# Another order of scores, side matmuls and values in the attention's double step

**Profiler page.** One profiled execution on the slowest core, in us unless ns is written; L12 is line 12 of the kernel. 1 busy time (PEld: TensorE's weight loads), 2 busy tenths in 40 slices (PEclk: granted clock), 3 DMA queues, 4 the chain that ended last, 5 costly groups with the idle time before them and its releaser, 6 DMA issues.

```text
span 3599.5 us, 102686 instructions; the slowest of 8 cores (3569.5 to 3599.5 us)
## 1 busy us (share of the span) xinstructions
PE 3247.5 (90%) x41762; PEld 2031.1 (56%) x41762; DVE 1612.4 (45%) x3809; ACT 3118.7 (87%) x3610; POOL 1662.5 (46%) x2093
## 2 busy tenths in 40 slices
PE   4899999889989998898999999999999999999986
PEld 2455555545555555455566666666666666666653
DVE  3566666565666665673333333333233333333322
ACT  4588888945888889348999999999999999999995
POOL 3666556474655663773334323432343234323412
PEclk9889999988999999999999999999999999999998
DMA  9711212262121223890111011111111111111101
GB/s 260 194 41 49 72 47 50 65 162 72 44 69 47 50 44 88 205 219 20 33 38 41 19 36 36 43 20 33 38 44 19 33 39 44 19 33 39 37 14 36
DMA packets 278457, 224.40 MB, mean 62 GB/s; under 512 B 214768, under 2 KB 231536, under 8 KB 278000
## 3 DMA queue, kind: packets, MB, share of 16 engines
q1 hardware_dynamic: 278000, 217.84, 24.4%
HBM read 113.51 MB, written 52.95 MB: 46 GB/s over the span
## 4 chain that ended last, share of the span: by engine, by line
PE 59%; ACT 17%; DVE 11%; DMA 4%; POOL 4%; issue 4%; SPq 1%; DVEq 0%; POOLq 0%; ACTq 0%
PE ps L947 18%; ACT R L1073 16%; PE ps L968 14%; PE ps L965 11%; PE ps L897 8%; PE ps L903 5%; DVE Osb L1263 3%; DVE svt L1277 2%; DVE R L1308 1%; PE ps L854 1%; ACT th L1085 1%; PE ps L865 1%; POOL sm L625 1%; DMA S<-mix 1%; DMA hsc<-hTq 1%
## 5 line engine op out<-in xcount | busy, mean ns | idle before, releaser
L1073 ACT ACTIVATE R<-ps 128x1024 bf16<-128x1024 f32 x3072 | 2865.2, 1075 | 122.5 <-PE ps L947 118.0
L965 PE MATMUL ps<-VA,R 128*128 128x65 bf16 x12288 | 1415.4, 195 | 107.1 <-DVE Osb L1263 104.8
L968 PE MATMUL ps<-VB,R 128*128 128x129 bf16 x12288 | 1485.0, 221 | 0.0
L965 PEld LDWEIGHTS ps<-VA,R 128*128 128x128 bf16 x12288 | 1055.4, 98 | 633.5 <-issue 548.7
L968 PEld LDWEIGHTS ps<-VB,R 128*128 128x128 bf16 x12288 | 1113.5, 97 | 145.8 <-issue 11.0
L947 PE MATMUL ps<-R,kT 64*128 64x256 bf16 x12288 | 1042.3, 274 | 93.9 <-ACT R L1073 58.3
L622 POOL TENSOR_SCALAR sm<-sm 128x2 f32<-128x2 f32 (+2 forms) x384 | 91.4, 238 | 1443.3 <-DVE dsc L1370 1245.1
L947 PEld LDWEIGHTS ps<-R,kT 64*128 64x128 bf16 x12288 | 440.9, 94 | 389.5 <-issue 214.9
L897 PE MATMUL ps<-W,hTq 128*128 128x512 bf16 x2048 | 618.2, 388 | 15.1 <-DVE svt L1277 8.1
L1263 DVE COPY Osb<-ps 128x388 f32<-128x388 f32 x256 | 143.7, 561 | 993.9 <-PE ps L968 993.9
L1277 DVE COPY svt<-ps 128x512 f32<-128x512 f32 x244 | 168.6, 691 | 524.9 <-PE ps L897 520.9
(11 more groups left out here) (108 smaller groups left out, 2666.2 us busy)
## 6 DMA issues: line engine op xcount, KB each, us to landing
xr<-xs SPq DMA_DIRECT2D x78, 512.0 KB, 6.2
ys<-xr SPq DMA_DIRECT2D x64, 512.0 KB, 3.1
hsc<-hTq SPq DMA_DIRECT2D x64, 256.0 KB, 5.3
hTq<-hsc SPq DMA_DIRECT2D x64, 256.0 KB, 4.7
mix<-xs SPq DMA_DIRECT2D x29, 512.0 KB, 6.0
VB<-wqg SPq DMA_DIRECT2D x16, 512.0 KB, 6.0
R<-xs SPq DMA_DIRECT2D x15, 512.0 KB, 5.8
W<-wkv SPq DMA_DIRECT2D x8, 640.0 KB, 15.3
```

Source lines behind the costliest of these rows:

```text
L965: pe.matmul(ps[:, 3072 + qt * 65:3072 + (qt + 1) * 65], lhsT=e[:, ca:ca + 128], rhs=VA[:, tile, ua, 0:65], start=(kb == 0 and kk == 0 and ...
L968: ins = pe.matmul(ps[:, 3202 + qt * 129:3202 + (qt + 1) * 129], lhsT=e[:, cb:cb + 128], rhs=VB[:, tile, i, 0:129], start=False, stop=(kb = ...
L1073: ins = act.activation(out=E[g % 4], in_=ps[:, sl * 512:sl * 512 + 1024], func=AF.Exp, scale=0.125)
```

**Timings so far.**

- time, median of 3 (lowest, highest): 3582.57 us (3580.42, 3586.72)
- profiled execution: its time, its span: 3601.11 us, 3599.5 us (core 5, the slowest)
- spans of the 8 cores: 3569.5 to 3599.5 us
- mean granted clock of TensorE: 0.969 to 0.980
- busy, share of the span: PE 3247.5 us (90%), ACT 3118.7 us (87%), DVE 1612.4 us (45%), POOL 1662.5 us (46%)
- exponentials (L1073, x3072): busy 2865.2 us
- copy of a pair's sums (L1263, x256): 0.56 us each
- chain of waits, share of the span: PE 59%, ACT 17%, DVE 11%, DMA 4%, POOL 4%, issue 4%

**Computes.**

```python
h = rmsnorm(x, g_norm[l])
proj = jnp.einsum('bsd,de->bse', h, w_in[l])
qa, ka, va, ga, qb, kb, vb, gb = jnp.split(proj, IN_SPLITS, axis=-1)
...
oa = gqa_attention(qa, ka, va).reshape(Bsz, S, A_WIDTH) * jax.nn.silu(ga)
...
ob = diff_attention(qb, kb, vb, lam)          # softmax maps A1 - lam * A2 weight the values
ob = rmsnorm(ob, b_subln[l]) * (1.0 - lam_init)
ob = ob.reshape(Bsz, S, B_WIDTH) * jax.nn.silu(gb)
mixed = jnp.concatenate([oa, ob], axis=-1)
return x + jnp.einsum('bse,ed->bsd', mixed, w_out[l])
```

**Change tried.** Within a double step TensorE's order was scores, scores, values (2D-3), side matmuls, values (2D-2); it becomes scores, scores, side matmuls, values (2D-2), values (2D-1). The odd iterations' values thus come one double step earlier, and now wait for their own exponential; the wait of odd exponentials for a free buffer E goes, as the order gives it. A pair ends in double step D with 2D a multiple of its iterations, so VectorE copies its sums in that step, behind the copies of the units; each sequence has one double step less behind its last.

```diff
--- before.py
+++ after.py
@@ -130,8 +130,8 @@
 
     def pair_end(self, D):
 
-        if D >= 1 and (2 * D - 2) % self.ni == 0 and 2 * D - 2 > 0:
-            return (2 * D - 2) // self.ni - 1
+        if D >= 1 and 2 * D % self.ni == 0:
+            return 2 * D // self.ni - 1
         return None
 
     def ends(self, D):
@@ -145,11 +145,11 @@
     def events(self):
 
         out = []
-        for D in range(self.steps + 2):
+        for D in range(self.steps + 1):
+            out += [("unit", x) for x in self.ends(D)]
             p = self.pair_end(D)
             if p is not None:
                 out.append(("pair", p))
-            out += [("unit", x) for x in self.ends(D)]
         return out + ([("unit", x) for x in self.tail] if self.last else [])
 
     def tail_after(self, T, nt):
@@ -952,7 +952,7 @@
             p, kb = divmod(g, sq.ni)
             i, typ = pair_parts(p % 8)
             e = E[g % 4]
-            if g + 3 >= sq.total:
+            if g % 2 or g + 2 >= sq.total:
                 pe.wait_ge(s_exp, sq.it0 + g + 1)
             if kb == 0 and sq.pair0 + p:
                 pe.wait_ge(s_oev, sq.pair0 + p)
@@ -980,17 +980,16 @@
             pe.wait_ge(p_set, 5 if sq.idx else 4)
             pe.wait_ge(s_sev, sq.prologue[-1].u + 1)
             pe.wait_ge(s_q2, 2 * sq.idx + 2)
-            for D in range(sq.steps + 2):
+            for D in range(sq.steps + 1):
                 for g in (2 * D, 2 * D + 1):
                     if g < sq.total:
                         scores(sq, g)
-                if 0 <= 2 * D - 3 < sq.total:
-                    values(sq, 2 * D - 3)
                 if D < sq.steps:
                     for x, k in sq.plan[D]:
                         side(sq, x, k)
-                if 0 <= 2 * D - 2 < sq.total:
-                    values(sq, 2 * D - 2)
+                for g in (2 * D - 2, 2 * D - 1):
+                    if 0 <= g < sq.total:
+                        values(sq, g)
             if sq.last:
                 for x in sq.tail:
                     for k in range(8):
@@ -1071,10 +1070,7 @@
         def exponentials(sq, g):
             sl = 2 * (g % 3)
             ins = act.activation(out=E[g % 4], in_=ps[:, sl * 512:sl * 512 + 1024], func=AF.Exp, scale=0.125)
-            if g % 2 and g >= 5:
-                ins._wait_ge(s_pv, sq.it0 + g - 3)
-            else:
-                ins._wait_ge(s_qk, sq.it0 + g + 1)
+            ins._wait_ge(s_qk, sq.it0 + g + 1)
             ins.then_inc(s_exp, 1)
 
         def tanh(sq, x):
@@ -1422,17 +1418,17 @@
                 unit_copy(sq, x)
                 copied[0] += 1
 
-            for D in range(sq.steps + 2):
+            for D in range(sq.steps + 1):
                 if D % sq.nst == 0 and 0 < D < sq.steps:
                     up_to("unit", sq.find("QB", D // sq.nst, 1).u)
+                for x in sq.ends(D):
+                    copy_unit(x)
                 p = sq.pair_end(D)
                 if p is not None:
                     if p >= 2:
                         up_to("pair", p - 2)
                     pair_copy(sq, p)
                     copied[0] += 1
-                for x in sq.ends(D):
-                    copy_unit(x)
                 for _ in range(4):
                     if not next(work, False):
                         break
```

**After the run.** Run time went up by 1.9%.

The change made the kernel slower: 3651.01 us median against 3586.72 us of the kernel before in the same rounds, a ratio of 1.0186 (95% interval 1.0171 to 1.0200), where 3555 us had been forecast. By that ratio it cost about 67 us.

The account below looks back on a forecast made before the run. TensorE was taken to bound the two short sequences and ScalarE the long third one. Of at most 39.7 us of copy waits in the short ones, 28 us were taken: 3582.6 - 28 = 3554.6, say 3555 us, range 3536 to 3578.

Parts of the forecast that it names:

- The long sequence can gain nothing, ScalarE sets the pace: Third sequence: ScalarE spends 981.8 of 1,000 us in exponentials, 0.3 us idle before them; reordering TensorE gives nothing.
- The wait of odd exponentials that the change takes away: ScalarE: every odd exponential's wait for values is removed; it ended only 0.2 us of idle time.
- TensorE's wait for the copy of a pair's sums goes, since side matmuls and scores now cover it: Short sequences: side matmuls and both scores (0.61 us) cover the 0.56 us copy, saving at most 19.3 and 20.4 us.
- 28 of these 39.7 us come through: Short sequences, where TensorE is full: of at most 39.7 us of waits for the copy, 28 us are gained.
- A saved gap can come back as a wait of side matmuls for their bank: TensorE, short sequences: one of two reasons for discounting the 39.7 us to 28 us, without its own size.
- a discount of 12 us: From 39.7 to 28 us: some gaps fall where ScalarE sets the pace, some return as side matmuls' bank waits.
- The odd values' new wait for their own exponential is harmless: TensorE: with few side matmuls the cover is under an exponential, but scores ahead leave ScalarE another, so it doesn't starve.
- The strongest way to a loss that the prediction named: Third sequence: odd values' wait delays scores, 0.04 us per double step over 1,024, 41 us, ending at 3596 us; slower 0.07.

**Why the prediction was wrong.**

Outcome: 1.9% slower, about 67 us, where 28 us less had been forecast. The main cause is VectorE's program, not TensorE's. With the new order on TensorE and ScalarE and VectorE's old program the kernel took 0.9928 of the time before; with one line changed so that no follow-up is taken in the double step in which a pair ends it took 0.9914; the whole change took 1.0186. So, beside TensorE's new order, VectorE's new program costs 1.0186 / 0.9928 - 1 = 2.6%, over 90 us, and turns a gain of 0.7% into a loss: its follow-up on a pair's sums stands ahead of the copies that free the side matmuls' PSUM bank, and TensorE's waits for them grew from 29.0 to 182.9 us.

- *The long sequence can gain nothing, ScalarE sets the pace.* Nearly right. It went from 1927.6 to 1918.5 us, and to 1910.5 us with VectorE's old program. ScalarE was busy 497.58 of 500 us there before, and 500.00 of 500 with TensorE's new order and VectorE's old program. That accounts for half of the 17 us: in that sequence its idle time fell by 9 us and its busy time for the same work by 8, and where the second part comes from is open. The wait of odd exponentials that the change takes away, which the prediction put at 0.2 us, ended 0.5 us of idle time in the whole run.
- *TensorE's wait for the copy of a pair's sums goes, since side matmuls and scores now cover it.* Right: 104.8 us in the whole run, 39.7 us of them in the short sequences, fell to 0.5 us in the whole run.
- *28 of these 39.7 us come through.* Without VectorE's part of the change the size would have been met, but by luck: 0.7% of 3583 us are 26 us (14 to 38 by the interval), and they came about in another way. The short sequences kept only 14.6 us, since part of the gaps came back as waits for the transposed mix (11.9 to 24.3 us) and for the side matmuls' bank (29 to 36 us); the long sequence, which was to give nothing, gave 17.1 us.
- *A saved gap can come back as a wait of side matmuls for their bank.* This was the step that failed: it was named, taken as a part of a discount of 12 us, and never priced. These waits were 29.0 us before and 182.9 us after. The prediction read TensorE's new order step by step and left out that the diff reorders VectorE's program, too: the copy of the sums moves a double step up and behind the unit copies, and the follow-up on it, taken four portions at the end of a double step, moves with it. Between a pair's copy and the unit copy of double step 5 of every 8 stand four portions where none stood, and seven for four at double step 2. A unit has one bank, so a late copy stops TensorE at the next unit's first matmul, with the values and scores behind it, and then ScalarE: 4.30 us on TensorE and 4.95 us on ScalarE at one place of the trace.
- *What a wait of TensorE costs.* The prediction counted waits by their length. Behind each of the 26 waits of 2.9 to 4.5 us in the short sequences of the changed kernel the granted clock fell to half, for 138.5 us in all with four other falls. With GpSimd's rotations cut those waits and all but two of the falls were gone, and TensorE's busy time for the same work in these sequences was 52.7 us less, beside 91 us less of waiting.
- *The odd values' new wait for their own exponential is harmless.* Right: TensorE's waits for exponentials before values are 2.5 us in the whole run, 2.1 before. There is more room than the prediction counted: by the diff three sets of values, two sets of scores and the side matmuls of two double steps stand between an odd iteration's scores and its values, not one set of values and side matmuls alone. The strongest way to a loss that the prediction named, this wait starving ScalarE in the long sequence, didn't happen: that sequence grew shorter.

What made the reordering dear is the length of VectorE's follow-up. It took 6.9 us at one place of the trace and 2.3 us where GpSimd's rotations were cut to an eighth, and with that cut in both kernels the change was a gain, 0.9805 against 0.9946 of the kernel before. So in these runs the loss needed both: the follow-up ahead of the unit copies, and GpSimd's long rotations beside it. That the rotations act by stretching VectorE's instructions is read from the traces; a kernel with a GpSimd as long, but off VectorE's way, was not tried. VectorE's total busy time doesn't show any of this (1612.4 us before, 1593.2 us after), nor does the mean of its products into the mix (414 and 419 ns): the stretched instructions had been there before, but seldom in front of a copy that TensorE waited for.

**What to carry to other kernels.**

When a diff reorders two engines, write down both programs: for each copy that frees a PSUM bank, count what stands ahead of it in its engine's program before and after, and price that by the longest durations of those instructions in the trace, not by their usual ones. Look at the granted clock behind TensorE's longest waits, too: here each of them cost more than its length. A gain that comes from an earlier release is given back where the work that the release sets off runs ahead of other releases. Here one line holds that work back in the double step in which a pair ends, and the kernel takes 0.9914 of the time before instead of 1.0186.

**What the runs showed of the hardware.**

TensorE's granted clock fell to half behind each of its 26 waits of 2.9 to 4.5 us in the short sequences of the changed kernel. At one place it was 1.00 during a wait of 4.30 us that ended at 513.8 us, 0.51 from 514.7 to 518.1 us, right behind it, and 1.00 in the 40.8 us that followed.

VectorE's products of two operands in SBUF ended with GpSimd's where both ran at once. This is GpSimd in the timeline of the changed kernel, around a pair's follow-up on VectorE:

```profile
505.98 1.27 POOL L703 TENSOR_TENSOR svt<-svt,gt 128x512 f32<-128x512 f32 x1
...
510.06 1.26 POOL L731 TENSOR_TENSOR svt<-svt,tabQ 128x512 f32<-128x512 f32 x1
511.40 1.26 POOL L734 TENSOR_TENSOR svt<-svt,tabQ 128x512 f32<-128x512 f32 x1
```

VectorE's product of 128x128 that starts at 510.17 us ends at 511.48, 0.16 us behind GpSimd's of 510.06 to 511.32; the next, of 511.51 us, ends at 512.81, 0.15 us behind GpSimd's of 511.40 to 512.66. Each takes 1.3 us, and 0.29 us with light rotations. GpSimd's own take 1.26 or 1.27 us there, which is their usual length (medians of 1.27 us over the trace): at this place VectorE alone pays. VectorE's instructions that read PSUM, with at most one operand in SBUF (0.69 and 0.56 us), stayed at their length in every kernel. The Trainium skill, page "SBUF — State Buffer", section "SBUF: two separate sides", says that VectorE (in a two-port mode, or with two SBUF inputs against a GpSimd instruction that reads SBUF) and GpSimd share a port pair that whoever starts first holds for its whole instruction, while the other is blocked; the trace agrees, with 1.3 us for 0.29 us where GpSimd had started 0.11 us earlier.
